# Value products of two attention pipelines issued one head a step, after the transposes

### What is the reference?

```python
def stick_breaking_attention(q, k, v):
    ...
        z = jnp.einsum('bhqd,bshd->bhqs', q_blk, k, preferred_element_type=F32) * scale
        ...
        w = jnp.where(causal, jnp.exp(log_beta + between), 0.0)
        return jnp.einsum('bhqs,bshd->bqhd', w.astype(v.dtype), v)

def sliding_window_attention(q, k, v, sinks, rel_bias_table):
    ...
    p = p / (jnp.sum(p, axis=-1, keepdims=True) + jnp.exp(sink - m))
    out = jnp.einsum('bnkgqs,bnskd->bnqkgd', p.astype(v.dtype), vb)

def mla_attention(q_nope, q_rope, k_nope, k_rope, v):
    ...
        p = jax.nn.softmax(s, axis=-1)
        return jnp.einsum('bhqs,bshd->bqhd', p.astype(v.dtype), v)

def even_mixer(h, w_in, sinks, rel_bias_table, w_out):
    ...
    return jnp.concatenate([o_a, o_b], axis=-1) @ w_out
```

### What does the change do?

In both attentions the values of one head are multiplied in every step from 3 on, at the end of the step and after the transposes; before, two heads were taken on every second step ahead of the transposes. Of the two pieces of the output projection in a step, one now stands before and one after the transposes. In the even attention (`both_heads`) each head's product writes all 128 output partitions, with a value operand of 128 columns of which 64 are zeros, and the pair accumulates in the bank; in MLA each head writes its own 64 partitions as before. A wait in `out_rows` for the queries' copy is dropped.

```diff
-            def out_rows(name, p0, queries_taken):
+            def out_rows(name, p0):
...
-                            if kt == 0 and b and hf == 0:
-                                pe.wait_ge(*queries_taken)
...
-            def heads_pipeline(t0, scores, bank_free, p_ready_of, values, fill, early, rate):
+            def heads_pipeline(t0, scores, bank_free, p_ready_of, values, fill, early, rate, both_heads=False):
...
-                    for _ in range(2 if s >= 6 else 0):
+                    if s >= 6:
                         next(fill, None)
-                    if s >= 4 and s % 2 == 0:
-                        pair = (t - 4) // 2
-                        pe.wait_ge(a_pt, t - 2)
-                        if pair:
-                            pe.wait_ge(att_lo, pair)
-                        for kt, tokens, cols in ((0, slice(0, S), slice(0, S)), (1, slice(P, S), slice(S, KEYS))):
-                            for e in range(2):
-                                m = pe.matmul(ps[3][e * HD:(e + 1) * HD, tokens], values(s - 4 + e, kt), pT[:, e, cols],
-                                              start=kt == 0, stop=kt == 1)
-                        m.then_inc(a_o, 1)
...
                         m.then_inc(a_t, 1)
+                    if s >= 6:
+                        next(fill, None)
+                    if s >= 3:
+                        h = s - 3
+                        pe.wait_ge(a_pt, t0 + h + 1)
+                        if h % 2 == 0 and t0 + h >= 2:
+                            pe.wait_ge(att_lo, (t0 + h) // 2)
+                        if both_heads:
+                            o, first, last = ps[3][:, 0:S], h % 2 == 0, h % 2 == 1
+                        else:
+                            o, first, last = ps[3][h % 2 * HD:(h % 2 + 1) * HD, 0:S], True, True
+                        pe.matmul(o, values(h, 0), pT[:, h % 2, 0:S], start=first, stop=False)
+                        m = pe.matmul(o[:, P:S], values(h, 1), pT[:, h % 2, S:KEYS], start=False, stop=last)
+                        if h % 2:
+                            m.then_inc(a_o, 1)
...
             def even_values(s, kt):
-                c = HD + (s if s < SB_HEADS else (s - SB_HEADS) // 4) * P
-                return (vaP if s < SB_HEADS else vbP)[:, kt, c:c + HD]
+                c = (s if s < SB_HEADS else (s - SB_HEADS) // 4) * P + (HD if s % 2 == 0 else 0)
+                return (vaP if s < SB_HEADS else vbP)[:, kt, c:c + P]
```

More of the change, by code:

```diff
@@ L1312, in even_values @@
             def even_values(s, kt):
-                c = HD + (s if s < SB_HEADS else (s - SB_HEADS) // 4) * P
-                return (vaP if s < SB_HEADS else vbP)[:, kt, c:c + HD]
-            heads_pipeline(0, even_scores, even_bank_free, even_p, even_values, out_rows("even_out", 0, (e_hi, 7)),
-                           even_queries(), {0: 1, 1: 1, 2: 3, 3: 2, 4: 1})
+                c = (s if s < SB_HEADS else (s - SB_HEADS) // 4) * P + (HD if s % 2 == 0 else 0)
+                return (vaP if s < SB_HEADS else vbP)[:, kt, c:c + P]
+            heads_pipeline(0, even_scores, even_bank_free, even_p, even_values, out_rows("even_out", 0),
+                           even_queries(), {0: 1, 1: 1, 2: 3, 3: 2, 4: 1}, both_heads=True)
             turned_rows(2, range(4), ended=0)
@@ L1412, in _ @@
             heads_pipeline(H, mla_scores, lambda h: pe.wait_ge(a_max, SW_HEADS + h + 1),
-                           lambda h: pe.wait_ge(a_p, SW_HEADS + h + 1), mla_values, out_rows("mla_out", KT, (qv_out, 10)),
+                           lambda h: pe.wait_ge(a_p, SW_HEADS + h + 1), mla_values, out_rows("mla_out", KT),
                            late_units(), {0: 2, 1: 1, 2: 1, 3: 1, 4: 1})
```

### Where does the old version spend its time?

How to read it: one execution, slowest core, us unless ns; L and a number is a source line. 1 busy time by engine, 2 the same in 40 slices (tenths; PEclk the granted TensorE clock), 3 DMA queues, 4 the chain that set the end, 5 groups by cost and what they waited for, 6 DMA issues and landing times.

```text
span 1270.1 us, 26462 instructions
## 1 busy us (share of the span) xinstructions
PE 1241.0 (98%) x9988; PEld 1118.7 (88%) x9988; DVE 897.0 (71%) x1739; ACT 668.2 (53%) x1281; POOL 241.3 (19%) x358
## 2 busy tenths in 40 slices
PE   7999999999999999999999999999999999999997
PEld 6999999899999988999889977888888977888886
DVE  6778888758765667878746667777746866877744
ACT  5565556543366647666535467434435677543432
POOL 0112222231344301333304000121200100122100
PEclk9999999999999999999999999999999999999999
DMA  8322112125411354555555422555454633445552
GB/s 355 116 101 69 68 68 78 59 78 189 166 68 68 105 180 156 191 176 188 189 190 205 166 100 100 178 186 196 173 195 172 212 114 126 173 172 192 188 188 88
DMA packets 27058, 189.95 MB, mean 150 GB/s; under 512 B 2992, under 2 KB 3248, under 8 KB 4816
## 3 DMA queue, kind: packets, MB, share of 16 engines
q1 hardware_dynamic: 25920, 182.61, 39.9%
q0 software_dynamic: 1040, 5.96, 1.4%
HBM read 186.47 MB, written 1.05 MB: 148 GB/s over the span
## 4 chain that ended last, share of the span: by engine, by line
PE 90%; DVE 4%; ACT 3%; issue 1%; DVEq 1%; DMA 1%; POOLq 0%; POOL 0%; ACTq 0%; SPq 0%
PE ps L617 35%; PE ps L565 16%; PE ps L678 12%; PE ps L680 6%; PE ps L929 3%; PE ps L761 1%; PE ps L590 1%; PE ps L769 1%; PE ps L597 1%; PE ps L1030 1%; PE ps L946 1%; PE ps L1020 1%; PE ps L589 1%; PE ps L829 1%; ACT h_both L1515 1%
## 5 line engine op out<-in xcount | busy, mean ns | idle before, releaser
L1537 ACT ACTIVATE w_hi<-ring 128x1024 fp32r<-128x1024 f32 x125 | 132.6, 1061 | 292.0 <-PE ps L617 152.8
L2110 DVE TENSOR_TENSOR w_lo<-ring,w_hi 128x1024 fp32r<-128x1024 f32 x125 | 155.6, 1245 | 129.2 <-ACT w_hi L1537 129.0
L678 PE MATMUL ps<-h_both,w_hi 128*128 128x512 f32 x672 | 237.7, 399 | 0.0
L680 PE MATMUL ps<-h_both,w_lo 128*128 128x256 f32 x672 | 188.7, 281 | 0.0
L617 PE MATMUL ps<-h_both,w_hi 128*128 128x256 f32 x912 | 165.7, 284 | 0.7 <-DVE w_lo L2116 0.7
L2116 DVE TENSOR_TENSOR w_lo<-ring,w_hi 128x1024 fp32r<-128x1024 f32 x125 | 157.8, 1262 | 0.0
L678 PEld LDWEIGHTS ps<-h_both,w_hi 128*128 128x128 f32 x672 | 126.3, 188 | 31.4
L565 PE MATMUL ps<-oT_r,ring_r 128*128 128x256 f32 x512 | 144.2, 282 | 0.0
L617 PEld LDWEIGHTS ps<-h_both,w_hi 128*128 128x128 f32 x912 | 142.5, 192 | 1.4 <-DVE w_lo L2116 1.1
L1542 ACT ACTIVATE w_hi<-ring 128x1024 fp32r<-128x1024 f32 x125 | 130.8, 1046 | 0.0
L617 PE MATMUL ps<-h_both,w_lo 128*128 128x256 f32 x456 | 129.0, 283 | 0.0
(11 more groups left out here) (443 smaller groups left out, 2907.5 us busy)
## 6 DMA issues: line engine op xcount, KB each, us to landing
ring<-in_weights SPq DMA_DIRECT2D x170, 1024.0 KB, 4.8
arena<-in_aux POOLq DMA_DIRECT2D x1, 2112.0 KB, 13.3
grow<-in_rows POOLq DMA_DIRECT2D x3, 512.0 KB, 4.0
cst<-in_consts SPq DMA_DIRECT2D x1, 1497.5 KB, 18.4
x<-in_x SPq DMA_DIRECT2D x2, 512.0 KB, 4.6
arena<-in_swbias POOLq DMA_DIRECT2D x1, 1024.0 KB, 9.3
arena<-arena POOLq DMA_DIRECT2D x1, 1024.0 KB, 13.2
out<-xn SPq DMA_DIRECT2D x4, 256.0 KB, 2.2
```

The lines of the kernel that those rows point to most:

```text
L678: pe.matmul(bank[:].rearrange("p (a t) -> p a t", a=2), hi, h_both[:, :, k, :], start=k == 0, stop=False)
L680: m = pe.matmul(bank[:, 0:S], lo, h_hi[:, k, :], start=False, stop=k == KT - 1)
L1537: act.activation(w_hi[:, half_of(u0, m), WH:], ring[:, (u0 + m) % RING, WH:], ACT.Copy).then_inc(w_hi_p, 1)
L2110: dve.tensor_tensor(w_lo[:, half_of(u0, m), WH:], ring[:, (u0 + m) % RING, WH:], w_hi[:, half_of(u0, m), WH:].bitcast(F32), ALU.subtract). ...
```

### How fast was the old version?

| | |
|---|---|
| median of three runs | 1271.69 us (1271.4 to 1271.99) |
| the profiled execution's own time, its span | 1271.99 us, 1270.1 us |
| TensorE busy | 1241.0 us (98% of the span) |
| VectorE, ScalarE busy | 897.0 us, 668.2 us |
| share of TensorE in the chain that ended last | 90% |
| TensorE busy, granted clock, 750 to 760 us (even attention) | 8.80 of 10.00 us, 1.00 |
| TensorE busy, granted clock, 1030 to 1040 us (MLA attention) | 8.36 of 10.00 us, 0.83 |
| TensorE busy, granted clock, 1040 to 1050 us (MLA attention) | 10.00 of 10.00 us, 1.00 |

### What did the forecast say?

TensorE's queue was taken to bound both attentions: 2.8 us added in the even attention and 5.2 in MLA, 8.0 together, less 3.4 back, about 4.6 us more; predicted 1275.8 us, range 1270.5 to 1279.5.

### Faster or slower?

New time over old: 1.0061, so slower.

The changed kernel takes 1279.6 us (median of four runs, 1279.25 to 1280.62) where the kernel before takes 1271.84: 7.8 us more, ratio 1.0061, 95% interval [1.0049, 1.0074]. The profiled execution took 1279.27 us, its span 1277.4 us.

What follows compares the result with a forecast made beforehand.

Steps and rivals of the forecast that it cites:

- That the overlap is lost: Value products, both attentions: two 64-column halves overlap today, 0.80 us a pair against 1.30; ending this adds 8.0 us together.
- The price of MLA's lone heads: MLA's value products: a head alone 0.65 us plus perhaps 0.15, a pair 1.60, 5.2 us more over eight pairs.
- What comes back: TensorE's waits in both attentions and the slow clock in MLA: 3.4 us given back in sum.
- The 1.20 us wait for the copied pT: Between one head's transposes and the next: the interval becomes even, so this wait should shrink by about 0.9 us.
- Both 0.4 us waits at the ends: Waits for the split output near the end of MLA and in the even attention: should vanish, worth 0.8 us.
- 2.27 us became 1.37: MLA's 2.27 us wait: the values of head 0 move into it, worth about 0.7 us.
- The clock: MLA, behind the 2.27 us wait: clock 0.83 over 10 us, 1.7 us lost, may go in part, worth about 1.0.
- Splitting the pair's output within one step: Pair's output in the new order: split within one step instead of two, some 2.4 us for that, no wait counted.
- The way to the other side: Both attentions: 64-column matmuls simply shorter, only 2.8 us added, some 5 us back, near 1269.5 us; chance of faster 0.15.

### Why was the prediction right in its direction and too low?

**The cause.** The kernel got 7.8 us slower because TensorE's queue got longer: the value products of two heads no longer run side by side on the two halves of the array, and in MLA each lone head pays for a change of shape. Before, a pair took 0.80 us and 0.15 us in the transposes behind it. Now a pair takes 1.30 us in the even attention and 2.00 us in MLA: 8 x 0.35 + 8 x 1.05 = 11.2 us of work. TensorE's busy time bears this out: it rose by 3.0 us in the even attention, and in MLA by 8.1 us against a kernel with the pairs of before at full clock. About 3.5 us came back in the profiled executions, 1.25 and 1.1 us of waits in the two attentions and 1.2 us of clock, which leaves 7.7; the profiled spans differ by 7.3 us.

**That the overlap is lost: right.** It was read from one comparison: two heads' values took 0.80 us where products with the same columns on the full array need 2 x 0.65. With the even attention's pair alone put on all 128 columns, in the old order, its eight instructions went from 0.80 to 1.31 us and the kernel from 1272.03 to 1273.98 us. The Trainium skill, TensorE: Matmul & The Clock Gate, section "Why this matters for your kernels", states that matmuls of few output columns run concurrently when each lands in its own column group; the 0.80 us agrees.

**The price of MLA's lone heads: the step that failed.** The prediction put a lone MLA head at 0.65 us plus perhaps 0.15, a pair at 1.60 and MLA's extra work at 5.2 us. The trace after has 1.00 us a head, 2.00 a pair, 8.4 us in all (8.1 by the busy time): about 3 us more. That is nearly all that was missing: the terms add up to 4.6 us on 1271.69, so to 1276.3 us, 3.3 below the 1279.6 measured. The time named, 1275.8 us, lies 0.5 us under its own sum. The 0.15 us had been read from the transposes behind the pair, which is the way out of the shape alone. The way in, it seems, was hidden in the pair's own time: 0.80 is 0.65 for two overlapping heads plus 0.15. A lone head pays one transition each way, 0.15 us in and 0.20 us out, and splitting the pair doubled their number. When MLA's products were put on all 128 columns with the order left as changed, the kernel fell from 1279.6 to 1275.35 us; when the even attention's were put on 64 columns, it rose to 1283.24 us. The Trainium skill, TensorEngine Tiling (Array Packing), section "Key Properties", states that a change of tiling mode drains TensorE; the times here fit that, with 0.57 for 0.43 us on the way in and 0.42 for 0.22 on the way out.

**What comes back: about right in sum, in part by luck.** 3.4 us were foretold, about 3.5 found. The 1.20 us wait for the copied pT shrank to 0.63, less than said. A wait of 0.93 us ahead of the first piece of the output projection, which the prediction left out, went, and one of 0.35 us for the first pair's split output came. Both 0.4 us waits at the ends went, but a new one of 0.30 us came in the even attention and one of 0.23 us in MLA. In MLA 2.27 us became 1.37, more than said. And 1.2 of the 3.5 us are clock, which no run ties to the change.

**The clock: the size was about right, the reason is open.** Before, the granted clock was 0.83 over the 10 us from 1030 us on, and 0.50, the lower of the two levels (1.2 GHz), from 1032 to 1035 us, right behind the 2.27 us wait; the prediction let a shorter wait cure part of that. After, with 1.37 us, the clock is 1.00 there. But with only the even attention's pair widened, MLA's code and its 2.27 us wait were those of before, and the clock was 1.00 too, the stretch 1.2 us shorter. With the projection's pieces alone moved, the same wait was followed by 0.83 again. So the same wait is followed by the slow stretch in some profiles and not in others. The three profiles with shorter waits there, 1.37 to 1.70 us, have none; that the shorter wait is the reason isn't shown.

**Splitting the pair's output within one step: nearly right.** No wait for it was counted; one of 0.35 us came up, for the split output of the first pair in the even attention.

**The new order as a cause: ruled out for the even attention.** With the output projection's pieces alone moved to both sides of the transposes, the kernel took 1271.85 us against 1272.03, no measurable difference. Values behind the transposes and one head a step can be judged in the even attention, as the old order was also run with the same 128-column products: TensorE is busy 62.13 us in the new order and 62.15 in the old, and the stage takes 63.41 and 64.01 us. For MLA no run has the same shape in both orders; with its products on 128 columns, in the new order, TensorE is busy 56.58 us there against 53.48 with the pairs of before. Of these 3.1 us the lost overlap is 2.8, so little is left for the order.

**The way to the other side, that 64-column products are simply shorter:** ruled out. A lone head's two products on 64 columns take 0.57 and 0.22 us, against 0.43 and 0.22 on 128.

### What carries over to other kernels?

When two small matmuls write different column halves of a bank, compare their joint time with the same columns on the full array before separating them: the gap is overlap that a finer interleaving gives up. A change of matmul shape had a price on both sides here; look for the first instruction in the odd shape and for the first one behind it, and count how many such changes the new order has. On an engine that was busy 98% of the span, evening out waits of 0.4 to 2.3 us gave back some 2.3 us and couldn't pay for 11 us of added work.

### What did the hardware show unexpectedly?

Zero columns were cheaper than no columns: a lone head on 128 columns, half of them zeros, costs 0.65 us, on its own 64 columns 1.00 us with its transitions. And a wait of 2.27 us was followed by a stretch at half the clock in the profile of before (0.83 over 10 us), and by none, clock 1.00, in that of a kernel with the same code and the same wait at that place.
